# Two ordinary pairs instead of three in the second feed-forward, with a new order of sums and low halves

### Which function is being tuned?

```python
def swiglu(h, w_in, w_out):
    g, u = jnp.split(h @ w_in, 2, axis=-1)
    return (jax.nn.silu(g) * u) @ w_out          # D_FF = 2816

    h = rms_norm(x, norm_pre[2]) * (1.0 + sc3) + sh3
    x = x + 0.5 * g3 * rms_norm(swiglu(h, ffn_w_in[1], ffn_w_out[1]), norm_post[2])
```

### Which lines change?

The number of ordinary pairs becomes a value for each feed-forward, `EARLY = (3, 2)`: the first keeps three, the second has two, so that its third pair is computed with seven products. The counts that semaphores are compared with follow from it (`SEVEN_AT`, `SEVEN_END`, `HIDDEN`), and the slab buffers of `in1A` and `in1s` are assigned anew. In the second feed-forward VectorE makes the first weight sums before all else; the token sums are made in two parts, the blocks of the first tokens ahead of the last token tile's low half; the low halves of T1 and T2 move from GpSimd to VectorE; T3 is made after the first pair's weight low halves. ScalarE rounds the first weights after the first gate, and each token sum as it is made. GpSimd makes the low half of T4 after the first pair's value low halves.

```diff
-EARLY_PAIRS = 3
-SEVEN = FT - EARLY_PAIRS
+EARLY = (3, 2)
+SEVEN = tuple(FT - e for e in EARLY)
+SEVEN_AT = (0, SEVEN[0])
+SEVEN_END = (SEVEN[0], SEVEN[0] + SEVEN[1])
+HIDDEN = (EARLY[0], EARLY[0] + EARLY[1], EARLY[0] + 2 * EARLY[1])
...
-    ("in1A", 2 * EARLY_PAIRS, KEEP[:2] + [1, 2, 0] + KEEP[2:3], False),
-    ("in1B", 2 * EARLY_PAIRS, KEEP[:2] + [1, 2, 0] + KEEP[2:3], True),
-    ("in1s", 2 * SEVEN, [12, 9] + [1, 2, 0, 12] * SEVEN, False),
+    ("in1A", 2 * EARLY[1], KEEP[:2] + [1, 2], False),
+    ("in1B", 2 * EARLY[1], KEEP[:2] + [1, 2], True),
+    ("in1s", 2 * SEVEN[1], [12, 9, 0, 8] + [1, 2, 12, 0] * SEVEN[1], False),
...
 GpSimd: seven_low(f, p)
...
     low(*(x[:, KH:KT, :] for x in value)).then_inc(sem("seven_lo"), 1)
+    if p == SEVEN_AT[1]:
+        t4_low(1)
...
 ScalarE
     for grp, j in in1A, in1B:
+        if (grp, j) == (0, 0):
+            act.wait_ge(slab_done, BASE["in1A"] + 1)
+            next_hi()
+            h_high_half(1, 4)
+            h_hi(1, 4)
         after_slab(BASE[stage] + 2 * j)
         gate_out(...)
         if (grp, j) == (0, 0):
-            h_high_half(1, 4)
-            h_hi(1, 4)
-        if (grp, j) == (1, 0):
-            token_highs(1)
-        if (grp, j) == (1, 1):
             gate_highs(1, 0)
             value_highs(1, 0)
+        if (grp, j) == (0, 1):
+            token_high(1, T1)
+            token_high(1, T2)
+            token_high(1, T4)
+        if (grp, j) == (1, 0):
+            last_high(1, 0)
...
 VectorE
+def second_tokens_first_half():
+    dve.wait_ge(slab_done, BASE["in1A"])
+    dve.wait_ge(sem("h_lo"), NCH + 3)
+    dve.wait_ge(sem("h_hi"), NCH + 3)
+    whole(0, 0, T1[2])
+    link(whole(KH, 0, T4[2]))
+
+def second_tokens_t1_t2_t4():
+    t3, bsum = T3_IN[1], BSUM[1]
...
+    link(whole(0, HALF, t3))
+    V.tensor_tensor(T1[2], t3, T1[2], ALU.subtract).then_inc(sem("t_made"), 1)
+    whole(KH, HALF, bsum).then_inc(sem("b22_whole"), 1)
...
+    V.tensor_tensor(T2[2], bsum, T1[2], ALU.subtract).then_inc(sem("t_made"), 1)
...
+    V.tensor_tensor(T4[2], T2[2], T4[2], ALU.subtract).then_inc(sem("t_made"), 1)
+
+def second_tokens_t3():
+    V.tensor_tensor(t3, bsum, t3, ALU.subtract).then_inc(sem("t_made"), 1)
+
+def second_token_low(n, x):
+    dve.wait_ge(sem("t_hi"), 3 + n + 1)
...
+    V.tensor_tensor(lo, full, hi, ALU.subtract).then_inc(sem("t_lo"), 1)
...
+first_sums(1, 0)
+h_affine(1, 4)
+second_tokens_first_half()
+h_low(1, 4)
 early_hidden(0, 0)
-h_affine(1, 4)
-h_low(1, 4)
+second_tokens_t1_t2_t4()
 early_hidden(0, 1)
-token_combinations(1)
-early_hidden(0, 2)
+second_token_low(0, T1)
+second_token_low(1, T2)
+dve.wait_ge(slab_done, BASE["in1B"] + 2)
+last_sum(1, 0)
 early_hidden(1, 0)
-first_sums(1, 0)
-last_sum(1, 0)
+lows(1, 0)
+second_tokens_t3()
 early_hidden(1, 1)
-lows(1, 0)
-early_hidden(1, 2)
 seven_sums(1)
```

More of the change, by code:

```diff
@@ L48 @@
 STAGES = [
-    ("in0", 2 * EARLY_PAIRS, [0, 1, 2, 11, 0, 1], False),
-    ("in0s", 2 * SEVEN, [12, 2, 0, 1], False),
+    ("in0", 2 * EARLY[0], [0, 1, 2, 11, 0, 1], False),
+    ("in0s", 2 * SEVEN[0], [12, 2, 0, 1], False),
     ("out0A", FT, [0, 1, 2, 3], False), ("out0B", FT, [2, 4, 5, 0, 1], False),
@@ L123, in plan @@
         free[base["woA"] + n] = after
-    for n, after in ((0, base["woA"]), (1, base["woA"] + 1)) + ((5, base["in1A"] - 1),):
+    for n, after in ((0, base["woA"]), (1, base["woA"] + 1)):
         free[base["in1A"] + n] = after
@@ L128, in plan @@
     free[base["in1s"] + 1] = base["in1A"] - 1
+    free[base["in1s"] + 3] = base["in1A"] - 1
     return base, buf, free, order, need, fresh
@@ L368, in early_bank, with first_tokens @@
         return ((4, 0), (6, 2))[grp][j % 2] + u
+    def first_tokens(f):
+        return (T1, T2) if f else (T2, T1)
     def ring_entries():
@@ L373, in ring_entries @@
         entries = []
-        for _ in range(SEVEN):
+        for _ in range(max(SEVEN)):
             entries.append((RING[s1], RING[s2], RING[s4]))
@@ L480, in _ @@
         next_mod(2)
-        j = EARLY_PAIRS
+        j = EARLY[0]
         load(BASE["in0s"] + 1, 0, KT, w0[:, :, DFF + j * P:DFF + (j + 1) * P])
@@ L485, in _ @@
         load(BASE["in0s"], 0, KT, w0[:, :, j * P:(j + 1) * P])
-        for p in range(1, SEVEN):
-            j = EARLY_PAIRS + p
+        for p in range(1, SEVEN[0]):
+            j = EARLY[0] + p
             load_pair(BASE["in0s"] + 2 * p, w0, j)
@@ L520, in _ @@
         w1 = ffn_w_in[0, 1].rearrange("(k p) n -> p k n", p=P)
-        for j in range(EARLY_PAIRS):
+        for j in range(EARLY[1]):
             load_pair(BASE["in1A"] + 2 * j, w1, j)
-        for j in range(EARLY_PAIRS, FT):
-            load_pair(BASE["in1s"] + 2 * (j - EARLY_PAIRS), w1, j)
+        for j in range(EARLY[1], FT):
+            load_pair(BASE["in1s"] + 2 * (j - EARLY[1]), w1, j)
         wo1 = ffn_w_out[0, 1].rearrange("(k p) n -> p k n", p=P)
@@ L552, in low, with first_token_lows, t4_low @@
             return nc.gpsimd.tensor_tensor(lo, full, hi.bitcast(fp32), ALU.subtract)
-        def token_lows(f):
+        def first_token_lows():
             for n, x in enumerate((T2, T1)):
-                pool.wait_ge(sem("t_hi"), 3 * f + n + 1)
+                pool.wait_ge(sem("t_hi"), n + 1)
                 low(*(y[:, :, :] for y in x)).then_inc(sem("t_lo"), 1)
+        def t4_low(f):
+            pool.wait_ge(sem("t_hi"), 3 * f + 3)
+            low(*(y[:, :, :] for y in T4)).then_inc(sem("t4_lo"), 1)
         def seven_low(f, p):
@@ L562, in seven_low @@
             s1, _, s4 = S_AT[p]
-            p += f * SEVEN
+            p += SEVEN_AT[f]
             pool.wait_ge(sem("s_made"), 4 * p + 3)
@@ L566, in seven_low @@
             low(*(x[:, 0:KH, :] for x in gate)).then_inc(sem("seven_lo"), 1)
-            if p == f * SEVEN:
-                pool.wait_ge(sem("t_hi"), 3 * f + 3)
-                low(*(y[:, :, :] for y in T4)).then_inc(sem("t_lo"), 1)
+            if p == SEVEN_AT[f]:
+                if f == 0:
+                    t4_low(0)
             pool.wait_ge(sem("seven_hi"), 7 * p + 4)
@@ L581, in _ @@
                 continue
+            if i == BASE["out0A"]:
+                first_token_lows()
             if i in (BASE["out0A"], BASE["out1A"]):
-                token_lows(int(i == BASE["out1A"]))
-            if i in (BASE["out0A"], BASE["out1A"]):
-                for p in range(SEVEN):
+                for p in range(SEVEN[int(i == BASE["out1A"])]):
                     seven_low(int(i == BASE["out1A"]), p)
@@ L788, in out_banks_free @@
             if b != 1:
-                n = (b // 2 + 1) * SEVEN
+                n = SEVEN_END[b // 2]
                 if grp == 0 and blk == 0:
@@ L843, in seven_products @@
                 pe.wait_ge(sem("hid_a"), p - 1)
+            if first and f:
+                pe.wait_ge(sem("gate_ready"), HIDDEN[1])
             product(x, quadrant(gate, 0, KH), b11).then_inc(sem("product"), 1)
@@ L846, in seven_products @@
             if first:
-                pe.wait_ge(sem("t_lo"), 3 * f + 1)
+                pe.wait_ge(sem("t_lo"), 2 * f + first_tokens(f).index(T2) + 1)
                 if f:
-                    pe.wait_ge(sem("hid_ready"), 2 * EARLY_PAIRS)
+                    pe.wait_ge(sem("hid_ready"), HIDDEN[1])
             elif second and not f:
-                pe.wait_ge(sem("hid_ready"), EARLY_PAIRS)
+                pe.wait_ge(sem("hid_ready"), EARLY[0])
             elif not second:
@@ L857, in seven_products @@
             if first:
-                pe.wait_ge(sem("t_lo"), 3 * f + 2)
-                pe.wait_ge(sem("hid_ready"), (1 + f) * EARLY_PAIRS)
+                pe.wait_ge(sem("t_lo"), 2 * f + 2)
+                pe.wait_ge(sem("hid_ready"), HIDDEN[f])
             elif not second:
@@ L872, in seven_products @@
             if first:
-                pe.wait_ge(sem("t_lo"), 3 * f + 3)
+                pe.wait_ge(sem("t4_lo"), f + 1)
             elif not (f and second):
@@ L918, in _ @@
         late_mods(2)
-        for j in range(1, EARLY_PAIRS):
+        for j in range(1, EARLY[0]):
             if j == 1:
@@ L934, in _ @@
         last_mod = MOD_LATE - len(MOD_AFTER) - 1
-        for p in range(SEVEN):
+        for p in range(SEVEN[0]):
             seven_products(0, p)
@@ L1202, in _ @@
                 if j > 1:
-                    pe.wait_ge(sem("hid_ready" if u else "gate_ready"), 2 * EARLY_PAIRS + j - 1)
+                    pe.wait_ge(sem("hid_ready" if u else "gate_ready"), HIDDEN[1] + j - 1)
                 slab(i, (bank(early_bank(1, j, u)),), h_tiles, (G_COLS[1],)).then_inc(slab_done, 1)
-        for p in range(SEVEN):
+        for p in range(SEVEN[1]):
             seven_products(1, p)
@@ L1334, in out_group @@
                 if b != 1 and grp == 0:
-                    for j in range(EARLY_PAIRS + 2 * m + 3, min(FT, EARLY_PAIRS + 2 * m + 5)):
+                    e = EARLY[b // 2]
+                    for j in range(e + 2 * m + 3, min(FT, e + 2 * m + 5)):
                         whole_high(b // 2, j)
```

(91 more changed lines are left out.)

14 lines of the change are left out of this document (7 added, 7 removed).

### What did one profiled run look like?

The page is one execution under the profiler, slowest core; times in us unless marked ns, Lnnn a source line. Parts: engine busy times, 40 slices in busy tenths (PEclk is TensorE's granted clock), DMA queues, the critical chain, the costliest instruction groups (busy, mean ns, idle before and its releaser), DMA issues.

```text
span 1397.4 us, 23473 instructions
## 1 busy us (share of the span) xinstructions
PE 1376.4 (98%) x9537; PEld 1257.1 (90%) x9537; DVE 747.2 (53%) x1109; ACT 582.5 (42%) x946; POOL 724.6 (52%) x530
## 2 busy tenths in 40 slices
PE   6999999999999999999999999999999999999998
PEld 5799898999888888999999999988999999998886
DVE  5686565766702431478776312235977666675033
ACT  5243333434534663244445222257344443455243
POOL 0475545465966672324223433542576555667653
PEclk9999999999999999999999999999999999999999
DMA  9756666233545541212112222333122223334465
GB/s 344 263 171 212 218 230 211 61 92 91 177 123 173 189 173 49 61 54 62 54 42 64 76 76 76 103 109 91 46 76 83 77 83 91 91 106 153 135 195 181
DMA packets 215294, 173.34 MB, mean 124 GB/s; under 512 B 6472, under 2 KB 175636, under 8 KB 215060
## 3 DMA queue, kind: packets, MB, share of 16 engines
q1 hardware_dynamic: 212448, 170.61, 39.1%
q10 hardware_dynamic: 2740, 1.24, 0.3%
HBM read 168.65 MB, written 3.17 MB: 123 GB/s over the span
## 4 chain that ended last, share of the span: by engine, by line
PE 92%; DVE 2%; DMA 2%; POOL 2%; ACT 1%; SPq 1%; issue 0%; DVEq 0%; ACTq 0%; POOLq 0%
PE PP L818 33%; PE PP L616 24%; PE PP L635 9%; PE PP L637 9%; PE PP L636 9%; PE PP L674 2%; DMA W_in<-in_ffn_w_in 1%; PE PP L889 1%; PE PP L660 1%; PE PP L1015 1%; PE PP L1031 1%; POOL W_lo L543 0%; DMA W_in<-in_ffn_w_out 0%; PE PP L1085 0%; POOL O_lo L543 0%
## 5 line engine op out<-in xcount | busy, mean ns | idle before, releaser
L543 POOL TENSOR_TENSOR W_lo<-W_in,W_hi 128x512 fp32r<-128x512 f32 (+1 forms) x304 | 380.2, 1277 | 445.2 <-ACT W_hi L1223 437.9
L552 POOL TENSOR_TENSOR W_lo<-W_in,W_hi 128x512 fp32r<-128x512 f32 x112 | 176.2, 1587 | 184.2 <-ACT S_hi L1450 182.3
L1223 ACT ACTIVATE W_hi<-W_in 128x1024 fp32r<-128x1024 f32 x143 | 150.9, 1057 | 224.5 <-PE PP L637 119.9
L635 PE MATMUL PP<-W_hi,Mlo 128*128 128x512 f32 x440 | 172.1, 391 | 0.4 <-DVE W_lo L1850 0.3
L637 PE MATMUL PP<-W_hi,Mhi 128*128 128x512 f32 x440 | 171.3, 389 | 0.0
L636 PE MATMUL PP<-W_lo,Mlo 128*128 128x512 f32 x440 | 171.2, 389 | 0.0
L616 PE MATMUL PP<-Hhi,W_hi 128*128 128x320 f32 (+2 forms) x608 | 146.7, 316 | 0.0
L616 PE MATMUL PP<-Hlo,W_hi 128*128 128x320 f32 (+2 forms) x608 | 142.4, 309 | 0.0
L616 PE MATMUL PP<-Hhi,W_lo 128*128 128x320 f32 (+2 forms) x608 | 142.2, 309 | 0.0
L818 PE MATMUL PP<-Hhi,W_hi 128*128 128x320 f32 x452 | 141.2, 312 | 0.5 <-DVE TT L2007 0.5
L818 PE MATMUL PP<-Hhi,W_lo 128*128 128x320 f32 x452 | 139.7, 309 | 0.0
(11 more groups left out here) (297 smaller groups left out, 3002.1 us busy)
## 6 DMA issues: line engine op xcount, KB each, us to landing
W_in<-in_ffn_w_out SPq DMA_DIRECT2D x176, 256.0 KB, 3.2
W_in<-in_ffn_w_in SPq DMA_DIRECT2D x84, 512.0 KB, 4.3
modl<-in_w_mod SPq DMA_DIRECT2D x14, 2048.0 KB, 8.1
W_in<-in_w_in SPq DMA_DIRECT2D x32, 512.0 KB, 3.8
modw<-in_w_mod SPq DMA_DIRECT2D x4, 2048.0 KB, 14.4
HL<-g_rows SPq DMA_DIRECT2D x6, 512.0 KB, 6.5
V_in<-in_w_in SPq DMA_DIRECT2D x10, 256.0 KB, 3.7
O_in<-in_w_out SPq DMA_DIRECT2D x10, 256.0 KB, 5.6
```

The lines of the kernel that those rows point to most:

```text
L543: return nc.gpsimd.tensor_tensor(lo[:, k0:k1, :], full[:, k0:k1, :], hi[:, k0:k1, :].bitcast(fp32), ALU.subtract)
L552: return nc.gpsimd.tensor_tensor(lo, full, hi.bitcast(fp32), ALU.subtract)
L635: mm(out, xh, wh, start=lead and kk == 0, stop=False)
L1223: A(W[i][0], W[i][2], ACT.Copy).then_inc(hi_done, 1)
```

### How long did it take before?

| | before |
|---|---|
| time, median of 3 runs (lowest to highest) | 1400.44 us (1399.87 to 1401.21) |
| span of the profiled execution | 1397.4 us |
| TensorE (PE) busy | 1376.4 us, 98% |
| VectorE (DVE) busy | 747.2 us, 53% |
| ScalarE (ACT) busy | 582.5 us, 42% |
| GpSimd (POOL) busy | 724.6 us, 52% |
| TensorE's share of the chain of waits | 92% |
| granted TensorE clock | 0.9 or more of full speed in all 40 slices |

### Did it help?

The edit hardly moved the run time (+0.49%).

| | before | after |
|---|---|---|
| time, median of 4 runs (lowest to highest) | 1400.64 us (1399.87 to 1401.21) | 1406.96 us (1405.29 to 1408.56) |
| span of the profiled execution | 1397.4 us | 1403.7 us |
| TensorE busy | 1376.4 us | 1377.0 us |
| input half of the second feed-forward (first ordinary matmul to first matmul of the output half) | 963.88 to 1242.05: 278.17 us | 963.52 to 1245.98: 282.46 us |
| output half (its first matmul to TensorE's last) | 1242.05 to 1391.53: 149.48 us | 1245.98 to 1397.78: 151.80 us |

The change made the kernel slower: the ratio after to before is 1.0049, with a 95% interval of 1.0037 to 1.0062. The kernel before has one run more here than in the table ahead of the change, which moves its median from 1400.44 to 1400.64 us. The profiled execution of after took 1405.91 us.

A forecast was written before the change was run, and what follows sets the result against it. The prediction took TensorE to bound the kernel: 1.80 us saved by the exchanged pair against 4.35 us more waits in the first seven-product pair, 2.6 us slower, 1403.0 us, range 1398.2 to 1407.0 us.

The forecast's parts named there:

- VectorE's chain: Before the first seven-product pair: some 25 us of VectorE work after 973.0 us, at uncontended lengths, just reaching 998.2 us.
- The saving: TensorE, second feed-forward: an ordinary pair costing 14.12 us exchanged for a seven-product pair costing 12.32 us saves 1.80 us.
- perfect preparation: First seven-product pair without its 0.95 us excess over the next: gain could reach 2.75 us, time 1397.7 us.
- the size of the waits: First seven-product pair: about 5.3 us of waits instead of 0.95 us, so 4.35 us more.
- The mechanism: Before the first seven-product pair: VectorE's operations stretch when GpSimd works, 3.45 us for one on 512 elements.
- about 9 us of GpSimd's work: GpSimd's first weight low halves and the low half of T4, said to fall inside VectorE's chain, about 9 us.

### Why was the prediction right in its direction and too small in its size?

The change replaces one ordinary pair of the second feed-forward by a seven-product pair and rearranges VectorE's and ScalarE's work before the first such pair. It was forecast to make the kernel 2.6 us slower; it became 6.3 us slower (1400.64 to 1406.96 us, ratio 1.0049, 1.0037 to 1.0062), inside the range given, just under its upper end.

**The main cause** is contention between VectorE and GpSimd in the stretch before the first seven-product pair, which is 14 us shorter now. GpSimd's low halves for that pair stretched VectorE's token operations from 1.49 us to 2.1 to 2.6 us each, and with the operations behind them VectorE's chain grew by about 7.4 us. The sum that the fourth product waits for ended at 1004.7 us, where TensorE could have used it at 997.9 us. With GpSimd's low halves for that pair and for T4 cut to one column, equally many matmuls, and VectorE's work in place, the operations took 1.49 us again, the input half took 7.00 us less, and the kernel took 1398.49 us against 1398.80 us before.

**The saving was right.** An exchanged pair was said to save 1.80 us of TensorE's time, and perfect preparation 0.95 us more, 2.75 us in all. Without the contention the input half was 2.71 us shorter than before.

**VectorE's chain was right at uncontended lengths.** It was said to reach just to the fourth product's start, 998.2 us. Without GpSimd's work the decisive sum ended at 997.4 us.

**The first step that failed: the size of the waits**, "about 5.3 us of waits in the first pair instead of 0.95 us". The 0.95 us was the first pair's length over the next pair's, and by the same measure the loss after the change was 7.0 us (19.33 us against 12.32 us). The mechanism was right and the term 1.7 us too small. TensorE's idle time in the pair was 5.0 us, close to the 5.3 us; the other 2 us were mainly matmuls at half clock behind the first wait. They did not set the length, for VectorE's sum ended only 0.1 us before the fourth product began.

The prediction named about 9 us of GpSimd's work inside VectorE's chain and gave no working from there to 5.3 us. By an estimate from the traces (five low halves of 512 elements at 1.3 us, that of T4 at 2.9 us) it was 9.4 us, and 7.4 us of it came back as stretch, so only about 2 us of it cost VectorE nothing.

The Trainium skill, in "SBUF — State Buffer", section "SBUF: two separate sides", says that the pair of ports that VectorE and GpSimd share is an exclusive lock: of a VectorE operation with two SBUF inputs and a GpSimd operation that reads SBUF, the one that starts first gets the pair for its whole instruction, and the other fully blocks. The trace agrees: GpSimd's 512-element low halves took 1.3 us with VectorE idle (four in 5.04 us in the kernel before) and 2.3 to 2.5 us beside VectorE's token operations, so each engine waited for the other in turn.

**The step that was missing: the output half**, +2.32 us, a third of the measured loss, which the forecast put at nothing without giving a reason. It looked at the hand-over into the seven-product pairs and not at the one out of them. The ordinary pairs' hidden tiles can be rounded while the last seven-product pair still runs; with two of them instead of three ScalarE starts the output half one tile behind, and a pair of tiles is then split a weight slab later. TensorE waited 1.7 us for those halves in two waits. With one more tile rounded ahead the waits for them vanished and 1.40 us of the 2.32 us came back; the rest became, at least in part, a wait of 0.6 us for a weight slab's low half.

The input half alone lost 4.29 us where 2.55 us were forecast. The terms that make up the traces' difference are 2.55 us forecast, 1.74 us more in the input half, 2.32 us in the output half, and 0.36 us off ahead of all this, which is 6.25 us. The change adds no work to that earlier part; one wait for ScalarE took 0.9 us there in place of 1.5 us, and why is open. That the time still fell inside the range, by 0.04 us, was luck: the output half's loss was not in the sum.

**Other causes.** VectorE's two added low halves are a smaller part of the same loss: cut to one column, they gave back 2.35 us of the input half and not the 5.6 us they lasted, mostly because GpSimd's work then stretched an operation behind them by 2.2 us. The new order is not to blame: with three ordinary pairs it took 1399.63 us (ratio 1.0005, 0.9995 to 1.0015), and the pair's exchange with the old order took 1411.48 us, 12.2 us over before. The new order halves the damage that the missing time does.

### What carries over to other kernels?

When work that prepares a stage gets less time, add up VectorE's operations with two inputs in SBUF and GpSimd's over the stretch as one engine's time, not as two. Moving an operation from one to the other gained nothing here: with the two low halves given back to GpSimd the kernel had 1.0071 of before's time in place of 1.0049, with intervals that overlap a little, and in the traces its input half took 4.6 us more, 1.9 us of it because VectorE's chain ended later and the rest at the lower clock told of below. And when the number of units in a stage changes, follow both hand-overs, into the stage and out of it: whatever ran ahead by that count loses its lead.

### What did the runs show of the hardware that was not expected?

Two waits of TensorE of almost 4 us were followed by matmuls at the lower clock, and whether that cost time depended on what came next. The windows of TensorE of the kernel after (stretch, its length, busy us, instructions, granted clock, DMA share, GB/s), and then those of the kernel with the low halves given back to GpSimd:

```profile
995.00:998.00 3.00, 0.00 (x0) 1.00 0.30 90
998.00:1000.00 2.00, 1.63 (x7) 0.64 0.00 0
1000.00:1002.00 2.00, 2.00 (x9) 0.51 0.00 0
1002.00:1004.00 2.00, 1.69 (x12) 1.00 0.00 0
```

```profile
1002.00:1004.00 2.00, 0.00 (x0) 1.00 0.00 0
1004.00:1006.00 2.00, 0.36 (x1) 0.71 0.00 0
1006.00:1008.00 2.00, 2.00 (x9) 0.50 0.00 0
1008.00:1010.00 2.00, 2.00 (x9) 0.50 0.03 8
1010.00:1015.00 5.00, 5.00 (x30) 0.83 0.34 98
```

Behind waits of 3.9 and 3.8 us the granted clock was 0.5 of full speed (1.2 GHz in place of 2.4 GHz), and matmuls of 320 columns followed each other every 0.27 us in place of 0.147 us. Behind the wait of 1.1 us ahead of the fourth product of the kernel after it stayed at full speed. In the kernel after the low clock cost nothing more, because the fourth product had to wait for VectorE until 1004.7 us anyway. In the other kernel the low clock lay behind the last wait of the pair: from 1005.64 to about 1011.5 us matmuls ran at half pace, and two products took 6.31 us (1005.64 to 1011.95 us) in place of 3.52 us: about 2.8 us lost on top of the wait of 3.8 us. In these two kernels such a wait had a second price, and it was paid only where no further wait followed that hid it.
